# Softmax division moved from the probabilities to the attended outputs, with a new order of query blocks and a new order of buffers in SBUF

**Profile.** How to read it: one execution, slowest core, us unless ns; L and a number is a source line. 1 busy time by engine, 2 the same in 40 slices (tenths; PEclk the granted TensorE clock), 3 DMA queues, 4 the chain that set the end, 5 groups by cost and what they waited for, 6 DMA issues and landing times.

```text
span 2973.8 us, 35750 instructions
## 1 busy us (share of the span) xinstructions
PE 2846.8 (96%) x14612; PEld 2258.0 (76%) x14612; DVE 1558.2 (52%) x1953; ACT 727.0 (24%) x1063; POOL 1013.4 (34%) x441
## 2 busy tenths in 40 slices
PE   7999999999999999999999897999899999999997
PEld 4888888778888887776886554666787888888886
DVE  4753235643233324557999457995454333333337
ACT  5001124432001113453211553543111100011111
POOL 1533223444444443441222104001344444444441
PEclk9999999999999999999999897999999999999998
DMA  8631113232111122352232000002311111111111
GB/s 300 198 93 43 36 69 108 85 92 79 49 49 49 44 76 87 91 159 57 61 104 73 15 1 1 2 2 105 136 47 46 45 47 49 49 49 43 49 49 64
DMA packets 253831, 208.64 MB, mean 70 GB/s; under 512 B 22907, under 2 KB 238474, under 8 KB 253322
## 3 DMA queue, kind: packets, MB, share of 16 engines
q1 hardware_dynamic: 250682, 198.50, 21.6%
q10 hardware_dynamic: 3024, 8.39, 0.7%
HBM read 184.84 MB, written 20.97 MB: 69 GB/s over the span
## 4 chain that ended last, share of the span: by engine, by line
PE 77%; DVE 17%; issue 3%; ACT 2%; DMA 0%; POOL 0%; SPq 0%; ACTq 0%; DVEq 0%; POOLq 0%
PE PS L1122 18%; PE PS L1132 17%; PE PS L872 13%; PE PS L1068 10%; DVE MB L2323 6%; PE PS L1084 5%; PE PS L1354 3%; PE PS L856 3%; DVE STEP L2409 2%; PE PS L1275 2%; PE PS L1325 1%; DVE NMX L2448 1%; PE PS L1299 1%; DVE PB L2401 1%; PE PS L1186 1%
## 5 line engine op out<-in xcount | busy, mean ns | idle before, releaser
L748 POOL TENSOR_TENSOR WHI<-RAW,ZERO 128x1024 fp32r<-128x1024 f32 x144 | 277.5, 1927 | 1191.7 <-PE PS L1132 297.2
L761 POOL TENSOR_TENSOR WLO<-RAW,WHI 128x1024 fp32r<-128x1024 f32 x112 | 270.3, 2413 | 483.1 <-ACT WHI L1478 483.1
L750 POOL TENSOR_TENSOR WLO<-RAW,WHI 128x1024 fp32r<-128x1024 f32 x144 | 397.4, 2759 | 11.3
L872 PE MATMUL PS<-H,WHI 128*128 128x512 f32 x864 | 270.8, 395 | 10.0 <-DVE L L1823 7.9
L872 PE MATMUL PS<-L,WHI 128*128 128x512 f32 x864 | 267.7, 391 | 0.0
L872 PE MATMUL PS<-H,WLO 128*128 128x512 f32 x864 | 267.5, 391 | 0.0
L1592 ACT ACTIVATE RL<-PS 128x1024 f32<-128x1024 f32 x48 | 49.3, 1027 | 880.2 <-PE PS L1122 880.2
L2234 DVE TENSOR_TENSOR FT<-RL 128x1024 f32<-128x1024 f32 x48 | 92.8, 1934 | 321.0 <-ACT RL L1592 321.0
L1478 ACT ACTIVATE WHI<-RAW 128x1024 fp32r<-128x1024 f32 x112 | 118.7, 1060 | 474.2 <-PE PS L1068 201.2
L1068 PE MATMUL PS<-H,WHI 128*128 128x512 f32 x512 | 203.5, 398 | 2.6 <-POOL WLO L761 2.0
L1068 PE MATMUL PS<-L,WHI 128*128 128x512 f32 x512 | 201.1, 393 | 0.0
(11 more groups left out here) (350 smaller groups left out, 5501.2 us busy)
## 6 DMA issues: line engine op xcount, KB each, us to landing
RAW<-w_fc SPq DMA_DIRECT2D x96, 512.0 KB, 3.9
RAW<-w_ff SPq DMA_DIRECT2D x64, 512.0 KB, 3.7
RAW<-w_in SPq DMA_DIRECT2D x62, 512.0 KB, 3.9
ADA<-w_ada SPq DMA_DIRECT2D x32, 512.0 KB, 5.3
RAW<-w_out SPq DMA_DIRECT2D x24, 512.0 KB, 4.0
ADA_FIRST<-w_ada SPq DMA_DIRECT2D x16, 512.0 KB, 9.5
X<-x_scratch SPq DMA_DIRECT2D x2, 4096.0 KB, 13.4
GB<-gate_scratch SPq DMA_DIRECT2D x8, 1024.0 KB, 4.9
```

The costliest lines, as they stand in the source:

```text
L748: nc.gpsimd.tensor_add(WHI[j][:, 0:n], RAW[j][:, 0:n], ZERO[:, 0:1].to_broadcast([P, n])).then_inc(s_whi, 1)
L750: nc.gpsimd.tensor_sub(WLO[j][:, 0:n], RAW[j][:, 0:n], WHI[j][:, 0:n].bitcast(F32)).then_inc(s_w, 1)
L761: nc.gpsimd.tensor_sub(WLO[w % 2][:, :], RAW[w % 2][:, :], WHI[w % 2][:, :].bitcast(F32)).then_inc(s_w, 1)
L872: last = mm(bank(b + t), wt[:, k, :], a[:, k * S + t * HALF:k * S + (t + 1) * HALF], start=(k == 0 and n == 0), stop=(k == KC - 1 and n == 2))
```

**Timings so far.**

| what | value |
|---|---|
| time, median of 3 runs | 2973.64 us (2973.1 to 2974.06) |
| the profiled execution's own time, and its span | 2975.58 us, 2973.8 us |
| TensorE busy over the span | 2846.8 us (96%) |
| VectorE, ScalarE, GpSimd busy over the span | 1558.2, 727.0, 1013.4 us |
| dense attention with its start | about 1657 to 1843 us of the span |
| sparse attention | about 1843 to 2046 us of the span |
| TensorE's waits for scaled PB, 1657 to 1850 us | 30.6 us in 23 waits |
| the same, 1870 to 2050 us | 5.9 us in 14 waits |

**Computes.**

```python
# dense: 8 heads, causal, query blocks of 128
logits = (einsum('bqhd,bshd->bhqs', qn, k_nope) + einsum('bqhr,bsr->bhqs', qr, k_rope)) * B_QK_DIM ** -0.5
logits = where(causal, logits, NEG_INF)
p = softmax(logits, axis=-1)
y_b = einsum('bhqs,bshd->bqhd', p, v)

# sparse: 8 heads that share keys and values; 256 keys chosen for each query, bias by bucket of distance
logits = einsum('bqhd,bqkd->bqhk', qb, k_sel) * A_HEAD_DIM ** -0.5 + bias
p = softmax(where(valid, logits, NEG_INF), axis=-1)
y_a = einsum('bqhk,bqkd->bqhd', p, v_sel)

merged = gate_a * (y_a @ w_branch_a) + gate_b * (y_b @ w_branch_b)
x = x + merged @ w_out
```

**Change tried.** The probabilities are no longer scaled. TensorE transposes them as soon as the exponential is there. For each pair of tiles VectorE writes the inverses of both row sums, each repeated 64 times, to a 128x128 buffer; TensorE transposes it into the PSUM bank of the pair's output; for each two pairs ScalarE copies 256 columns of spread inverses to SBUF (RBS), and VectorE multiplies the outputs in PSUM by them on their way to YB or YA. That took the place of ScalarE's plain copy of four pairs. The dense query blocks go 0, 7, 1, 6, 2, 5, 3, 4. The weight buffers RAW, WHI and WLO stand first in SBUF, the work area ahead of Y and X, and small buffers are placed anew, with a decay table loaded by two transfers instead of one. Cut to its core:

```diff
-        X0 = taken[0]
-        X = place("X", KC * S)
+        RAW = [place(f"RAW{j}", 1024) for j in range(2)]
+        WHI = [place(f"WHI{j}", 1024, F32R) for j in range(2)]
+        WLO = [place(f"WLO{j}", 1024, F32R) for j in range(2)]
         H0 = taken[0]
         H = place("H", KC * S, F32R)
         L0 = taken[0]
         L = place("L", KC * S, F32R)
+        K0 = taken[0]
+        WKW = 13 * S
+        WK = place("WK", WKW)
         Y0 = taken[0]
         Y = place("Y", KC * S)
-        RAW = [place(f"RAW{j}", 1024) for j in range(2)]
-        WHI = [place(f"WHI{j}", 1024, F32R) for j in range(2)]
-        WLO = [place(f"WLO{j}", 1024, F32R) for j in range(2)]
+        X0 = taken[0]
+        X = place("X", KC * S)
...
-        RINV = region("RINV", Y0 + 7616, 8)
+        RBS = [region(f"RBS{j}", K0 + 12288 + 256 * j, 256) for j in range(2)]
+        RINV = [region(f"RINV{j}", K0 + 12800 + 128 * j, 128) for j in range(4)]
...
-        A2H = region("A2H", Y0, 8 * S, F32R)
-        A2L = region("A2L", K0, 8 * S, F32R)
+        A2H = region("A2H", K0, 8 * S, F32R)
+        A2L = region("A2L", Y0, 8 * S, F32R)
...
-        ATT = [(b, 2 * c + e) for c in range(4) for b in range(NB) for e in range(2)]
+        WIDE_WITH_NARROW = [0, 7, 1, 6, 2, 5, 3, 4]
+        ATT = [(b, 2 * c + e) for c in range(4) for b in WIDE_WITH_NARROW for e in range(2)]
         ATT += [(b, r + 4 * e) for b in range(NB) for r in range(4) for e in range(2)]
-        PAIRS, PAIR_GROUPS = 64, 16
+        PAIRS, PAIR_GROUPS = 64, 32
+        def scaled(g):
+            return g + 1 if g < 16 else 16 + 4 * (g - 15)
+
...
-                pe.wait_ge(s_norm, n + 1)
+                pe.wait_ge(s_exp, n + 1)
...
-                if p % 4 == 0 and p >= 8:
-                    pe.wait_ge(s_oe, p // 4 - 1)
+                if p % 2 == 0 and p >= 4:
+                    pe.wait_ge(s_oe, scaled(p // 2 - 2))
+                out = bank(6 + (p // 2) % 2)
...
-                        last = mm(bank(6 + (p // 4) % 2)[64 * e:64 * e + 64, (p % 4) * P:(p % 4 + 1) * P], v,
-                                  PTS[n % 4][:, t * P:(t + 1) * P], start=(t == 0), stop=(t == b))
-                last.then_inc(s_pv, 1)
+                        mm(out[64 * e:64 * e + 64, (p % 2) * P:(p % 2 + 1) * P], v,
+                           PTS[n % 4][:, t * P:(t + 1) * P], start=(t == 0), stop=(t == b))
+
+                pe.wait_ge(s_ri, p + 1)
+                transpose(out[:, (2 + p % 2) * P:(3 + p % 2) * P], RINV[p % 4][:, :]).then_inc(s_pv, 1)
...
-            pe.wait_ge(s_oe, PAIR_GROUPS)
...
-            def attended_copied(g):
-
-                act.wait_ge(s_pv, 4 * g + 4)
-                src = bank(6 + g % 2)
-                if g < 8:
-                    c, at = g // 2, HALF * (g % 2)
-                    A(chunk(YB, c)[:, at:at + HALF], src, ACT.Copy).then_inc(s_oe, 1)
-                else:
-                    b = g - 8
-                    if b == 0:
-                        act.wait_ge(s_aq2, 4)
-                    for r in range(2):
-                        part = src[64 * r:64 * r + 64, :].rearrange("p (j e c t) -> p j e c t", e=2, c=4, t=STEPQ)
-                        for e in range(2):
-                            dst = YA[64 * e:64 * e + 64, :].rearrange("p (c b j t) -> p b j c t", c=4, b=NB, t=STEPQ)
-                            A(dst[:, b, 16 * r:16 * r + 16], part[:, :, e], ACT.Copy
-                              ).then_inc(s_oe if r and e else s_act, 1)
+            def inverse_copied(g):
+
+                act.wait_ge(s_pv, 2 * g + 2)
+                if g >= 2:
+                    act.wait_ge(s_oe, scaled(g - 2))
+                A(RBS[g % 2][:, :], bank(6 + g % 2)[:, 2 * P:4 * P], ACT.Copy).then_inc(s_rbc, 1)
 
             for n in range(128 + 3):
                 if n < 128:
                     act.wait_ge(s_nm, n + 1)
                     if n >= 2:
                         act.wait_ge(s_pt, n - 1)
-                    if n >= 4:
-                        act.wait_ge(s_ri, n - 3)
+                    if n >= 8:
+                        act.wait_ge(s_ri, n // 2 - 3)
                     if n in (64, 65):
                         act.wait_ge(s_pbz, n - 63)
                     w = att_width(n)
                     A(PB[n % 2][:, 0:w], bank(2 * (n % 2), 2)[:, 0:w], ACT.Exp, bias=NMX[:, n % 2:n % 2 + 1],
-                      accum_out=RSUM[:, n % 4:n % 4 + 1]).then_inc(s_exp, 1)
+                      accum_out=RSUM[:, n % 8:n % 8 + 1]).then_inc(s_exp, 1)
                 if 0 <= n - 1 < 128:
                     probs_copied(n - 1)
-                if n >= 10 and n % 8 == 2:
-                    attended_copied((n - 10) // 8)
-            act.wait_ge(s_oe, PAIR_GROUPS)
+                if n >= 6 and n % 4 == 2:
+                    inverse_copied((n - 6) // 4)
+            act.wait_ge(s_oe, scaled(PAIR_GROUPS - 1))
...
-            def probs_normed(n):
-                dve.wait_ge(s_exp, n + 1)
-                inverse = RINV[:, n % 4:n % 4 + 1]
-                V.reciprocal(inverse, RSUM[:, n % 4:n % 4 + 1]).then_inc(s_ri, 1)
-                dve.wait_ge(s_ri, n + 1)
-                probs = PB[n % 2][:, 0:att_width(n)]
-                V.tensor_scalar(probs, probs, inverse, None, ALU.mult).then_inc(s_norm, 1)
+            def sums_inverted(p):
+                at = slice(2 * p % 8, 2 * p % 8 + 2)
+                dve.wait_ge(s_exp, 2 * p + 2)
+                if p >= 4:
+                    dve.wait_ge(s_pv, p - 3)
+                V.reciprocal(RINV[p % 4][:, :].rearrange("p (e n) -> p e n", e=2),
+                             RSUM[:, at].rearrange("p (e o) -> p e o", o=1).broadcast_to([P, 2, 64])).then_inc(s_ri, 1)
+
+            def attended_scaled(g):
+
+                dve.wait_ge(s_rbc, g + 1)
+                src, inverse = bank(6 + g % 2)[:, 0:2 * P], RBS[g % 2]
+                if g < 16:
+                    narrow, wide = WIDE_WITH_NARROW[2 * (g % 4):2 * (g % 4) + 2]
+                    blocks = chunk(YB, g // 4).rearrange("p (b s) -> p b s", b=NB)[:, narrow:wide + 1:wide - narrow]
+                    pair = lambda t: t.rearrange("p (b s) -> p b s", b=2)
+                    V.tensor_mul(blocks, pair(src), pair(inverse[:, :])).then_inc(s_oe, 1)
+                else:
+                    b, h = divmod(g - 16, 2)
+                    if g == 16:
+                        dve.wait_ge(s_aq2, 4)
+                    for r in range(2):
+                        rows = slice(64 * r, 64 * r + 64)
+                        heads = lambda t: t.rearrange("p (j e c t) -> p j e c t", e=2, c=4, t=STEPQ)
+                        for e in range(2):
+                            dst = YA[64 * e:64 * e + 64, :].rearrange("p (c b j t) -> p b j c t", c=4, b=NB, t=STEPQ)
+                            V.tensor_mul(dst[:, b, 16 * r + 8 * h:16 * r + 8 * h + 8], heads(src[rows, :])[:, :, e],
+                                         heads(inverse[rows, :])[:, :, e]).then_inc(s_oe, 1)
...
-                if n:
-                    probs_normed(n - 1)
+                if n >= 3 and n % 2:
+                    sums_inverted((n - 3) // 2)
                 dve.wait_ge(s_lg, n + 1)
                 w = att_width(n)
                 if n >= 2:
                     dve.wait_ge(s_exp, n - 1)
                 V.reduce_max(NMX[:, n % 2:n % 2 + 1], bank(2 * (n % 2), 2)[:, 0:w], AX, negate=True).then_inc(s_nm, 1)
-            probs_normed(127)
+                if n >= 7 and n % 4 == 3:
+                    attended_scaled((n - 7) // 4)
+            sums_inverted(63)
+            attended_scaled(31)
...
```

More of the change, by code:

```diff
@@ L183, in build @@
         SSQ = place("SSQ", 8)
[L184 to L188, removed]
+        DLT = place("DLT", 8)
+        KDEC = place("KDEC", 8)
+        assert Y0 % S == 0 and taken[0] <= arena_words - 16, taken[0]
         def region(name, start, words, dt=F32):
@@ L205, in build @@
         CX = region("CX", K0 + 4096, S)
-        CU = region("CU", K0 + 5120, S + 2)
-        CT = region("CT", K0 + 6152, S)
-        SQ = [region("SQ0", K0 + 12304, S), region("SQ1", K0 + 7176, S)]
+        CU = region("CU", Y0 + 6144, S + 2)
+        CT = region("CT", K0 + 5120, S)
+        SQ = [region("SQ0", K0 + 12288, S), region("SQ1", K0 + 6144, S)]
         SCALE_ROW = SQ[0][0:1, :]
[L210 to L213, removed]
+        ROT_C = region("ROT_C", K0 + 7168, S)
+        ROT_S = region("ROT_S", K0 + 8192, S)
+        DEC = region("DEC", K0 + 9216, S)
+        ACC = region("ACC", K0 + 11264, S)
         R_QR, R_KR, R_VT, R_VTOK, R_G, R_KTOK, R_QD, R_SD = [region(n, X0 + 1024 * i, S) for i, n in enumerate(
@@ L286, in build @@
         REACHED = region("REACHED", K0 + 9216, GROUP)
-        REP = region("REP", K0 + 13328, P)
-        TAB = region("TAB", K0 + 13456, 8)
-        DLT = region("DLT", K0 + 13464, 8)
+        REP = region("REP", K0 + 10240, P)
+        TAB = region("TAB", K0 + 10368, 8)
         GB = [region(f"GB{j}", K0 + 2048 * j, 2 * S) for j in range(4)]
```

(18 more changed lines are left out.)

**Outcome.** The edit hardly moved the run time (-0.35%).

The kernel before took 2976.05 us (median of 20 runs, 2973.1 to 2982.69), the changed one 2963.95 us (median of 20, 2961.38 to 2975.85). The ratio is 0.9965, with a 95% interval of 0.9956 to 0.9973: faster by 0.35%, about 10 us. The medians alone differ by 12.1 us (a ratio of 0.9959, inside that interval).

What follows compares the result with a forecast made beforehand. TensorE was taken as the limit over the whole span, though not everywhere in the attentions, where VectorE's held-up scalings delayed the chain. Gains and costs summed to about -15 us, giving 2959 us, range 2946 to 2971.

Steps and rivals of the forecast that it cites:

- the new places of buffers: In the stages outside the attentions: moving the buffers was to change nothing.
- The scalings that GpSimd held up: Four VectorE scalings of PB, slowed while GpSimd writes QS: removing them was to save 17.5 us.
- the key split: At tile 52, VectorE arrives sooner while GpSimd still works; its casts and following operations probably wait, giving back 8 us.
- The row maximum of 0.28 us: On VectorE, read from PSUM in the middle of GpSimd's work: it took its usual time, unlike a held-up scaling.
- The mixed order: In the dense query blocks, a pair's second wide tile stands behind only narrow work: a cost of about 2 us.
- The recovered clock: TensorE's granted clock, 0.80 in the last dense round, was to recover: a gain of about 4 us.
- scalings behind the bias tables: In the attentions, removing the scalings of PB was also to save some 2 us behind the bias tables.
- The shorter chain: In the dense rounds, a shorter chain to the transposes was to gain about 4 us.
- the 64 spreading transposes: Additional TensorE transposes at 0.15 us each: up to 10 us, put at 7 since some fill gaps.
- The sparse tiles: VectorE and TensorE both nearly always busy there; a lighter VectorE was to yield about 6 us, mostly in narrow tiles.

**Why the prediction was right in its time and wrong in its cause.**

The forecast was 2959 us, in a range of 2946 to 2971 us, faster with a chance of 0.80. The measured 2963.95 us (ratio 0.9965) lies in the range, but that was luck. The attentions were to become some 15 us shorter and the other stages were to stay as they were; in the profiles the attentions became 8.3 us longer and the other stages 17.4 us shorter.

**The main cause.** The prediction said that the new places of buffers change nothing in the other stages, and gave no reason. They are what made the kernel faster. Before, the work area began 544 words past a multiple of 1024, 128 bytes off a multiple of 256 bytes, counted from the start of the arena. Matmuls of 512 columns whose moving operand (the one streamed through TensorE) lay there took 80.6 us for 256, and 78.8 us once it began at a multiple of 1024 words. The old kernel with nothing moved but that start and the small buffers that had stood ahead of it took 2959.7 us against 2977.0 us (ratio 0.9946), and the changed kernel with the work area and what follows shifted by 32 words took 2987.62 us, with 80.6 us for 256 again. The new division with its order of blocks, in the old places, was slower than the kernel before: 2983.32 us, ratio 1.0029 (1.0016 to 1.0043).

In the attentions the new division gained and the new order of blocks lost more: they took 389.7 us before, 398.0 us in the changed kernel, and 379.6 us in the changed kernel with the query blocks in ascending order. The dense tiles run in four rounds of 16, here cut at the first row maximum of each (us, and TensorE's granted clock in brackets):

| round | before | changed kernel | changed, blocks in ascending order | changed, key split eight tiles later |
|---|---|---|---|---|
| first | 46.9 (0.82) | 41.2 (0.99) | 35.6 (1.00) | 41.3 (0.99) |
| second | 39.4 (1.00) | 44.0 (0.93) | 37.6 (1.00) | 44.0 (0.93) |
| third | 43.2 (0.99) | 41.9 (1.00) | 37.9 (1.00) | 41.9 (1.00) |
| last | 55.4 (0.79) | 61.0 (0.80) | 57.6 (0.85) | 48.7 (0.93) |

**The scalings that GpSimd held up** were seen rightly, and so was what would come in their place. The prediction took off 17.5 us for them and gave 8 us back for the key split (two casts and two subtractions on VectorE). The term given back was too small: with the split eight tiles later, when GpSimd was done, the last dense round took 48.7 us in place of 61.0 us, and the kernel 2952.15 us. The four operations had taken 16.19 us, and took 3.84 us then. The row maximum of 0.28 us that the prediction took for one in the middle of GpSimd's work began at 1793.42 us, between two of its operations (the first ended at 1793.40 us, the second began at 1793.48 us). The reading holds all the same: in the changed kernel a row maximum from PSUM took 0.29 us in the middle of one. The Trainium skill, "GPSIMD Engine Reference", section 1 (Specifications), says that GpSimd shares its SBUF interfaces with VectorE and that it contends with VectorE instructions in a two-port mode or with two SBUF inputs. The trace agrees for the subtraction, which has two SBUF inputs (the two took 7.46 us, and 2.47 us once GpSimd was done), and for the row maximum from PSUM, which was not held up; that the casts ran in a two-port mode no row shows.

**The mixed order**, in which wide and narrow query blocks take turns, was put at a loss of 2 us, for the second wide tile of a pair that stands behind narrow work. The mechanism was seen in one place and the size was wrong: with the blocks in ascending order the changed kernel took 2951.18 us, 13 us less, and in the profiles the four dense rounds took 168.7 us in place of 188.1 us. In that place the transposes of the second wide tile waited 1.56 us for ScalarE's copy of the first and then ran at a granted clock of 0.51, in 1.90 us where eight others took 1.04 us at a clock of 1.00. How the whole loss divides between waits and clock is open.

**The recovered clock**, put at 4 us from the 0.80 of the last dense round, did not come there: that round ran at 0.80, against 0.79 before, with the next row maximum 16.8 us after the key split began; with the split later it ran at 0.93. It came in the first round, from 0.82 to 0.99. That round became 5.7 us shorter, where the prediction had only 2 us, for scalings behind the bias tables; how much of it is the clock was not measured apart.

**The shorter chain** to the transposes was right in kind: in ascending order the second round, undisturbed in both kernels, took 37.6 us against 39.4 us before. Over four rounds that would be about 7 us, more than the 4 us forecast. It already holds the spreading transposes of the inverses, eight in a round. TensorE's busy time in an undisturbed round was 36.51 us with them, and 36.29 us before: the 64 spreading transposes, put at 7 us, cost far less in the dense tiles.

**The sparse tiles** were to gain 6 us from a lighter VectorE. The time from the first row maximum of tile 64 to that of tile 127 rose from 192.5 to 197.2 us, all of it in the first 32 tiles (72.80 to 77.80 us). VectorE was not lighter: over the sparse tiles it had spent 33.5 us on scaling PB and 10.0 us on inverses, and spends 31.3 us on inverses, 18.3 us on scaling YA and 0.4 us on the last block of YB, which is 50.0 in place of 43.5 us. An inverse of 128x1 had taken 160 ns on average; one of 128x128 takes 948 ns. The groups of the changed kernel over the attentions:

```profile
L2398 DVE RECIPROCAL RINV<-RSUM 128x128 f32<-128x128 f32 x64 | 60.7, 948 | 3.1 <-ACT PB L1766 3.0
L2419 DVE TENSOR_TENSOR YA<-PS,RBS 64x128 f32<-64x128 f32 x64 | 18.3, 286 | 6.4 <-ACT RBS L1754 4.9
```

That is (948 - 160)/127 = 6.2 ns for each further element. The Trainium skill, "VectorE: DVE Perf Modes", section "First, the fixed hardware budget", describes the reciprocal as an iterative division with a repeat count of 8, and its section "Specifications" gives a clock of 0.96 GHz, at which 6.2 ns are an estimated 6 cycles. The trace agrees that each element costs several cycles, though fewer than eight.

That the wide inverses are what made the sparse tiles longer is argued, not shown. For it speaks that VectorE was busy for 75.95 of the 77.80 us, and for 68.82 of 72.80 us before; against it, that TensorE's busy time in these tiles rose too, from 60.94 to 66.24 us. No kernel with narrower inverses was run.

**What to carry to other kernels.**

Look up where the moving operands of the long products start before crediting a gain to new work: a work area that begins off alignment because small buffers stand ahead of it cost this kernel 0.54%, and moving the small buffers behind it was enough to win that back. Cut both profiles at landmarks and compare the stages that the change does not touch; had only the end time been looked at, attentions that became 8 us longer would have passed for the gain. Try a new order of work apart from the change that it is meant to help: the new division in the new places but in the old order took 2951.18 us, 13 us less than with the new order. When waits behind another engine are removed, what comes next on the freed engine arrives sooner and can wait for the same thing: place it by time, not only by order.

**What the runs showed of the hardware that was not expected.**

- TensorE matmuls of 128x512, one after the other at a granted clock of 1.00, cost some 7 ns more each (80.6 against 78.8 us for 256) when the moving operand starts 128 bytes past a multiple of 256 bytes in the arena than when it starts at a multiple of 4096 bytes. Three starts were tried: a multiple of 4096 bytes, and 128 and 2176 bytes past one, which cost the same. Where between them the cost begins is open, and so is whether the start of the weights matters, as theirs was always a multiple of 4096 bytes.
- Matmuls on an operand that is well placed paid as well when those between them read a badly placed one: 512 with A2H and WLO took 160.4 us beside a shifted A2L and 157.6 us beside an aligned one, with A2H not moved. With A2L alone shifted the three groups cost 5.4 us more than with none, and with A2H shifted too 10.3 us more.
- What GpSimd held up on VectorE went by the operation: a scaling from SBUF to SBUF took 5.75 us in place of 0.28 us, a cast 5.68 us in place of 0.69 us. An inverse of 128x128 took its 0.95 us amid GpSimd's work, a row maximum from PSUM 0.29 us, and a product of PSUM and SBUF 0.41 us.
- A reciprocal on VectorE takes 948 ns for 128 elements in a partition and 160 ns for one, so repeating an inverse 64 times by the reciprocal itself is dear.
